# Sampled queries spread over all rows by a DMA through DRAM, and three of eight score sums on ScalarE

## The edit

The query rows of the 8 sequences are written to a DRAM scratch tensor right after the first key norm, and the loading queue reads one row for all 128 partitions into a query buffer, ahead of the page loads. The eight spreads on TensorE, their copies on ScalarE and the copy `q_smp` on VectorE go. The sums of sequences 0, 2 and 4 are made by ScalarE, 32 copies of 64 columns with an accumulator each; VectorE keeps 1, 3 and 5 in new places, and 6 and 7 where they were. The count of finished sums is kept per buffer.

```diff
@@ -260,6 +260,7 @@
         qk_flat = qk_t[:, :, :, :].rearrange("p a h n -> p (a h n)")
+        q_scr = nc.dram_tensor("q_scr", (DEC, AW), F32, kind="Internal").ap()
         xe = qk_flat[:, 0:2 * D].rearrange("p (s n) -> p s n", s=2)
...
@@ -560,10 +559,19 @@
                     page(cache_k, j, j)
+                sp.wait_ge(q_out, l * 16 + 16)
+                sp.sem_inc(tick, 1)
+
+                def query(b, half):
+                    sp.dma_start(q_rep[:, half, :], q_scr[bass.ds(b, 1)].to_broadcast([P, AW])).then_inc(q_in[half], 16)
+
+                for half in range(2):
+                    query(half, half)
                 with sp.Fori(1, 4) as g:
                         sp.sem_inc(tick, 1)
+                        query(g * 2 + half, half)
                         for j in range(4):
...
@@ -571,7 +579,8 @@
                         page(cache_v, half * 4 + j, half * 4 + j)
-                sp.wait_ge(prod_read, l * 8 + 10)
+                for half in range(2):
+                    sp.wait_ge(prod_read[half], l * 4 + 5)
                 sp.sem_inc(tick, 1)
...
@@ -750,16 +759,6 @@

-                def spread(b):
-
-                    if b == 0:
-                        pe.wait_ge(q_smp_ok, l + 1)
-                        pe.wait_ge(conv_ok, l * 2 + 1)
-                    else:
-                        pe.wait_ge(rep_ok, l * DEC + b)
-                    pe.matmul(bank[7][:, :], ident[32:32 + DEC, 32 + b:33 + b].to_broadcast([DEC, P]), q_smp,
-                              start=True, stop=True).then_inc(rep_ps, 1)
-
                 def turn_u():
...
@@ -792,17 +790,13 @@
                 for i in range(2, TILES):
-                    qkv(i, range(KC // 2))
-                    spread(2 * i - 3)
-                    qkv(i, range(KC // 2, KC))
+                    qkv(i)
                     if i == 2:
                         means()
-                    spread(2 * i - 2)
                     turn_qk(i - 1)
                 variances()
-                spread(7)
                 turn_qk(TILES - 1)
...
@@ -1230,6 +1224,8 @@
                     dst = k_sample[at_l] if t == SAMPLE else k_prompt[at_l][:, t]
+                    if i == 0:
+                        act.dma_start(q_scr, qk_rows[0:DEC, 0, 0, :]).then_inc(q_out, 16)
                     act.dma_start(dst.rearrange("a p n -> (a p) n"), qk_rows[0:n, i % 2, 1, :]).then_inc(k_out[i % 2], 16)
...
@@ -1240,18 +1236,20 @@

-                def replicate(b):
-                    act.wait_ge(rep_ps, l * DEC + b + 1)
-                    if b >= 2:
-                        act.wait_ge(k_used, l * DEC + b - 1)
-                    act.activation(q_rep[:, b % 2, :], bank[7][:, :], ACT.Copy).then_inc(rep_ok, 1)
+                def score_sums(b):
+
+                    act.wait_ge(k_used, l * DEC + b + 1)
+                    for g in range(PAGES):
+                        for h in range(SUBS):
+                            row = qk_prod[:, b % 2, g, h * HD:(h + 1) * HD]
+                            act.activation(row, row, ACT.Copy, accum_out=sc_dec[:, g, b * SUBS + h:b * SUBS + h + 1])
+                    act.drain().then_inc(prod_read[b % 2], 1)

                 squares(1)
-                replicate(0)
                 rows_of_u()
-                replicate(1)
+                score_sums(0)
                 def squares_of_conv():
...
@@ -1263,15 +1261,13 @@
                         squares_of_conv()
-                    replicate(2 * i - 2)
                     keys_out(i - 1)
                     if i < 4:
-                        replicate(2 * i - 1)
+                        score_sums(2 * i - 2)
                 act.wait_ge(var_ps, l + 1)
                     .then_inc(std_ok, 1)
-                replicate(7)
                 keys_out(TILES - 1)
...
@@ -1401,8 +1397,8 @@
                             pool.wait_ge(page_in[half * 4 + j], l * 128 + g * 16 + 16)
-                        pool.wait_ge(rep_ok, l * DEC + g * 2 + (half + 1))
-                        pool.wait_ge(prod_read, l * DEC + g * 2 + (half + 1))
+                        pool.wait_ge(q_in[half], l * 64 + g * 16 + 16)
+                        pool.wait_ge(prod_read[half], l * 4 + g + 1)
                         pool.tensor_tensor(
...
@@ -1596,6 +1593,8 @@
                     v.drain()
+                    if i == 2:
+                        v.wait_ge(q_out, l * 16 + 16)
                     if i >= 2:
...
@@ -1649,7 +1648,7 @@
                                                qk_prod[:, b % 2, g, :].rearrange("p (h d) -> p h d", d=HD), AX, ALU.add)
-                    last.then_inc(prod_read, 1)
+                    last.then_inc(prod_read[b % 2], 1)

...
@@ -1675,8 +1674,6 @@
                 rows_norm(0)
-                v.tensor_copy(q_smp, qk_rows[0:DEC, 0, 0, :]).then_inc(q_smp_ok, 1)
-
                 tt(qk_new, qk_rows[0:DEC, 0, 0, :], qk_rows[0:DEC, 0, 1, :], ALU.mult)
...
@@ -1686,19 +1683,16 @@
                 rows_norm(1)
+                score_sums(1)
                 convolve_two(2, 1, 2)
                 rows_norm(2)
-                score_sums(0)
-                score_sums(1)
+                score_sums(3)
                 convolve_two(2, 2, 3)
                 rows_norm(3)
-                score_sums(2)
-                score_sums(3)
+                score_sums(5)
                 centre()
                 rows_norm(4)
-                score_sums(4)
-                score_sums(5)
                 inverse_of_conv()
```

More of the change, by code:

```diff
@@ L284, in hybrid_step @@
         su_rows = w_last[:, 0:2 * AW].rearrange("p (s n) -> p s n", s=2)
-        q_smp = v_rows[32:32 + DEC, SAMPLE, :]
         sc_dec = sb("sc_dec", [P, PAGES, DEC * SUBS])
@@ L381, in hybrid_step @@
         k_out = [sem("k_out0"), sem("k_out1")]
-        q_smp_ok = sem("q_smp_ok")
+        q_out = sem("q_out")
         qkt_ps = sem("qkt_ps")
         qkt_ok = sem("qkt_ok")
-        rep_ps = sem("rep_ps")
-        rep_ok = sem("rep_ok")
-        prod_read = sem("prod_read")
+        q_in = [sem("q_in0"), sem("q_in1")]
+        prod_read = [sem("prod_read0"), sem("prod_read1")]
         s_ps = sem("s_ps")
@@ L738, in qkv @@
                     if i == TILES - 1:
-                        pe.wait_ge(rep_ok, l * DEC + 6)
+                        pe.wait_ge(conv_ok, l * 2 + 1)
                         mm = pe.matmul(bank[7][0:1, 0:1], ones[:, 0:1], ones[:, 0:1], start=True, stop=True)
@@ L773, in _ @@
                 qkv(1)
-                spread(0)
                 turn_u()
@@ L859, in sampled_scores @@
                     pe.wait_ge(dec_in, l + 1)
+                    pe.wait_ge(prod_read[0], l * 4 + 5)
                     pe.sem_inc(tick, 1)
@@ L888, in sampled_values @@
                     mm.then_inc(v_used, 1)
-                pe.wait_ge(rep_ok, l * DEC + DEC)
                 scores(0)
@@ L1491, in _ @@
             v.wait_ge(start_in, 16)
-            v.sem_inc(prod_read, 2)
+            for half in range(2):
+                v.sem_inc(prod_read[half], 1)
             v.memset(u_t[:, :, 0:BUF], 0.0)
```

## The program it belongs to

```python
def diff_attend(q, k, v, q_pos, k_pos, lam):
    s = jnp.einsum('bqhd,bkhd->bhqk', q, k) * (HEAD_DIM ** -0.5)
    s = jnp.where(k_pos[None, :] <= q_pos[:, None], s, -jnp.inf)
    p = jax.nn.softmax(s, axis=-1)
    p = p.reshape(B, N_HEADS, 2, Tq, Tk)
    a = p[:, :, 0] - lam * p[:, :, 1]
    return jnp.einsum('bhqk,bkhe->bqhe', a, v)
...
q, k, v, u = project(h, w_in[l], q_norm_g[l], k_norm_g[l], pos_s)      # 8 sampled rows
k_past = cache_k[l, page_table].reshape(DB, past, N_SUB, HEAD_DIM)
att = diff_finish(diff_attend(q, concat(k_past, k), concat(v_past, v), pos_s, kpos_s, lam), ...)
u_ext = jnp.concatenate([state_conv[l], u], axis=1)
cnv = conv_branch(u_ext, conv_w[l], conv_b[l], conv_ln_g[l], conv_ln_b[l])   # 31 taps
```

## Where the time went without the edit

| what | value |
|---|---|
| median of three runs | 1486.23 us |
| the profiled execution | 1480.33 us |
| its span on the core | 1478.5 us |
| TensorE (PE) matmuls busy | 1292.9 us, 87% |
| VectorE (DVE) busy | 629.9 us, 43% |
| ScalarE (ACT) busy | 230.2 us, 16% |
| GpSimd (POOL) busy | 152.7 us, 10% |
| share of the chain that ended last: PE / DVE / DVE's queue / DMA | 59% / 22% / 8% / 4% |
| GpSimd's page products, 16 in two layers | 74.0 us, 4641 ns each |

### Profiler output for the unedited kernel

One profiled execution on the slowest core, in us unless ns is written; L12 is line 12 of the kernel. 1 busy time (PEld: TensorE's weight loads), 2 busy tenths in 40 slices (PEclk: granted clock), 3 DMA queues, 4 the chain that ended last, 5 costly groups with the idle time before them and its releaser, 6 DMA issues.

```text
span 1478.5 us, 14974 instructions
## 1 busy us (share of the span) xinstructions
PE 1292.9 (87%) x4622; PEld 608.7 (41%) x4622; DVE 629.9 (43%) x1268; ACT 230.2 (16%) x738; POOL 152.7 (10%) x79
## 2 busy tenths in 40 slices
PE   4999986899589999999568999767994899999993
PEld 3444444445344444444143444444452344444441
DVE  4669996641561110111047699966326510111100
ACT  2011333321100000000010222333211000000000
POOL 0002231000000111100100022400000001101001
PEclk9999996799789999999869999878996899999997
DMA  9501233474285999999870022325824759999973
GB/s 297 217 1 52 94 97 114 116 289 180 102 316 177 342 386 372 392 385 314 261 252 0 1 80 86 103 89 145 342 112 140 268 195 378 387 371 378 383 260 94
DMA packets 102123, 316.78 MB, mean 214 GB/s; under 512 B 10552, under 2 KB 11122, under 8 KB 101980
## 3 DMA queue, kind: packets, MB, share of 16 engines
q1 hardware_dynamic: 88576, 276.91, 50.5%
q0 software_dynamic: 8000, 24.26, 7.2%
q10 hardware_dynamic: 5468, 14.64, 2.6%
HBM read 292.75 MB, written 31.74 MB: 219 GB/s over the span
## 4 chain that ended last, share of the span: by engine, by line
PE 59%; DVE 22%; DVEq 8%; issue 4%; DMA 4%; SPq 1%; ACT 0%; POOLq 0%; POOL 0%; ACTq 0%
PE pair L1041 14%; PE pair L1068 11%; PE bank L1041 11%; PE pair L947 8%; DVE conv L1572 5%; PE pair L691 4%; PE bank L651 4%; DVEq L1590 4%; DVE conv L1588 3%; DVE ring L1472 2%; DMA x_rows<-qk_t,rows_g 2%; DVE sc_dec L1650 2%; DVE u_t L1472 1%; PE pair L820 1%; PE pair L823 1%
## 5 line engine op out<-in xcount | busy, mean ns | idle before, releaser
L1041 PE MATMUL pair<-ring,probs 128*128 128x512 f32 (+1 forms) x384 | 162.1, 608 | 1.9 <-DVE probs L1472 1.9
L1472 DVE TENSOR_TENSOR probs<-bank,vec_g 128x512 f32<-128x512 f32 x52 | 33.5, 686 | 303.0 <-PE bank L651 303.0
L1041 PE MATMUL bank<-ring,probs 128*128 128x512 f32 (+1 forms) x352 | 145.5, 607 | 0.0
L732 PE MATMUL pair<-ring,feat 128*128 128x512 f32 (+1 forms) x320 | 135.2, 595 | 1.6 <-ACT v_rows L1214 1.6
L1068 PE MATMUL pair<-ring,v_rows 128*128 128x512 f32 (+1 forms) x320 | 126.9, 594 | 1.9 <-DVE qk_t L2037 1.9
L691 PE MATMUL pair<-feat,ring 128*128 128x512 f32 x256 | 119.6, 630 | 8.9 <-DVE u_t L1472 8.0
L1406 POOL TENSOR_TENSOR w_last<-x 128x2048 f32<-128x2048 f32 x16 | 74.0, 4641 | 376.4 <-ACT x L1247 271.0
L1588 DVE SCALAR_TENSOR_TENSOR conv<-u_t,conv_w,conv 128x512 f32<-128x512 f32 x120 | 105.7, 922 | 5.1 <-issue 0.8
L1433 POOL DMA_INDIRECT x_rows<-qk_t,rows_g x32 | 49.6, 1551 | 509.6 <-DVE qk_t L2037 461.1
L1572 DVE SCALAR_TENSOR_TENSOR conv<-u_t,conv_w,conv 128x512 f32<-128x512 f32 x120 | 90.2, 752 | 17.2 <-issue 13.2
L2037 DVE TENSOR_SCALAR qk_t<-pair,gate 128x512 f32<-128x512 f32 x26 | 19.5, 751 | 168.5 <-PE pair L1074 90.8
(11 more groups left out here) (275 smaller groups left out, 1538.5 us busy)
## 6 DMA issues: line engine op xcount, KB each, us to landing
ring<-in_w_gate SPq DMA_DIRECT2D x24, 2048.0 KB, 20.8
ring<-in_w_up SPq DMA_DIRECT2D x22, 2048.0 KB, 22.0
ring<-in_w_down SPq DMA_DIRECT2D x20, 2048.0 KB, 11.5
ring<-in_w_in SPq DMA_DIRECT2D x10, 2048.0 KB, 14.2
x<-in_cache_k SPq DMA_DIRECT2D x64, 256.0 KB, 2.9
x<-in_cache_v SPq DMA_DIRECT2D x64, 256.0 KB, 2.9
feat<-in_w_down SPq DMA_DIRECT2D x8, 2048.0 KB, 20.9
w_last<-in_w_gate SPq DMA_DIRECT2D x6, 2048.0 KB, 16.1
```

What stands on the lines that cost most here:

```text
L732: mm = pe.matmul(dst[j][rows_at(t, j), :], feat[:, k, cols(t)], ring[:, j, k * AW:(k + 1) * AW], start=(k == 0), stop=(k == KC - 1))
L1041: mm = pe.matmul(bank[2 + 2 * b + j][rows, :], xe_t[:, b, k, rows], slots[s][:, k * F:(k + 1) * F], start=(k == 0), stop=(k == KC - 1))
L1472: return v.tensor_tensor(out, in0, in1, op)
```

## Forecast, written ahead of the run

VectorE was taken to set the end, with TensorE nearly full. Per layer, 13 us more holding against some 8 us removed gave net 5 us, 10 to 11 us in all: 1497 us, range 1484 to 1509.

## Measured

New time over old: 1.0116, so slower.

The changed kernel took 1503.69 us (median of four runs, 1500.67 to 1505.84) beside 1486.25 us for the kernel before on the same chip; the ratio is 1.0116, with a 95% interval of 1.0098 to 1.0135. It is slower by 17.4 us. The profiled execution took 1502.52 us with a span of 1500.6 us.

The account below looks back on a forecast made before the run.

Parts of the forecast that it names:

- The mechanism forecast: Convolution on VectorE: seven GpSimd products per layer fall into its steps, near 29 us of holding instead of 15.6 us.
- those that read two SBUF operands: VectorE beside a GpSimd product: operations reading two SBUF operands don't advance, while the reduces that sum scores aren't held.
- some 8 us per layer: VectorE's path up to the first softmax: total time the change was to remove, some 8 us per layer.
- 0.7 for the query copy: VectorE's path: the query copy goes, about 0.7 us per layer.
- 2.4 for one sequence's sums ahead of the last norm: VectorE ahead of the last key norm: one sequence's four reduces go, 2.4 us per layer.
- 3.8 behind it: VectorE between the sums' start and the softmax: about 3.8 of 8.1 us go, the reciprocal running beside transposes and scores.
- 1.2 for a hold at the first softmax: VectorE's first softmax step: its hold by a GpSimd product goes, 1.2 us per layer.

## Looking back

### Why the prediction was right

**The main cause.** The forecast was 1497 us (1484 to 1509), slower than before; measured were 1503.69 us against 1486.25 us. The change is slower because it moved GpSimd's page products beside VectorE's convolution steps, which stand still while a product runs. The mechanism forecast was seven products per layer inside convolution steps, at about 4.2 us each, 13 us more holding than before up to the last key norm. Measured in the first layer: seven products ran inside the steps, the three groups of convolution steps grew from 54.9 to 73.8 us, and two key norms lost holds of 2.6 us each, which makes 13.6 us. With the products cut to an eighth of their columns the changed kernel took 1458.97 us instead of 1503.69 us, with its loads, copies and sums in place.

**Which operations are held.** The prediction said: those that read two SBUF operands. With the accumulator of one channel group in PSUM and the other in SBUF, steps beside a product took 0.76 us and 4.2 to 4.6 us in turn; with both in PSUM, and some of TensorE's turns moved to free the banks, no step was longer than 0.76 us and the kernel took 1464.61 us. The reduces, with one SBUF operand, weren't held either; in the kernel before, where some of them ran beside products, the longest of the first layer took 687 ns (minimum, median and maximum in ns):

```profile
L1650 DVE TENSOR_REDUCE sc_dec<-w_last x32: 674/676/687, 168.5 to 237.6; 128x8 f32<-128x512 f32 x32
```

The Trainium skill, page "SBUF — State Buffer", section "Who interferes with whom", says the same as a rule: a VectorE instruction with two SBUF inputs contends with a GpSimd instruction that reads SBUF, and one with at most one SBUF input, outside VectorE's two-port modes, doesn't. The traces agree on both halves: a step with two SBUF operands took up to 5.08 us instead of 0.75 us, and steps from PSUM and reduces kept their time.

**What the change gave back was over-estimated.** The prediction counted some 8 us per layer: 0.7 for the query copy, 2.4 for one sequence's sums ahead of the last norm, 3.8 behind it, since the reciprocal would then run beside transposes and scores, and 1.2 for a hold at the first softmax. Measured in the first layer: 0.4, 1.3, 0.2 and 1.5 us, together 3.4. The step that failed is that of 3.8 us. The reciprocal needs the variance, which TensorE and ScalarE make from the centred rows. ScalarE's last row of it, before and, under it, after:

```profile
216.08 0.26 ACT L1272 ACTIVATE ring<-pair,const 128x8 f32<-128x8 f32 x1
```

```profile
231.52 0.26 ACT L1269 ACTIVATE ring<-pair,const 128x8 f32<-128x8 f32 x1
```

It ends 9.5 us after the centring before (206.83 to 216.34 us) and 9.3 us after the change (222.46 to 231.78 us). With the sums gone VectorE waited 4.76 us for it, and the reciprocal started 4.75 us after the last norm instead of 4.96. Likewise the sums ahead of the norm lay partly in a wait for the column means of the convolution: 0.75 us of waiting came in their place, and with one more sequence's sums moved from there behind the last norm, VectorE waited 3.42 us and no change in the time could be told (1501.33 us). These two terms are 2 x (3.6 + 1.1) = 9.4 us of over-counted gain, more than the 6.7 us between the forecast of 1497 us and 1503.69 us. Taken together, the 13.6 us held and the 3.4 us given back would make the change 20.4 us slower in two layers; the two profiled executions lie 22.2 us apart and the medians 17.4 us, so a rest of two or three microseconds isn't explained.

**Which half did it.** The queries by DMA with all sums left on VectorE took 1488.30 us, not distinguishable from before; the sums on ScalarE with the spreads left on TensorE 1491.99 us, 0.5% slower; both together 1.2%. Each half lets products start at another time, and only with both did three of them fall into the first group of steps.

**What the change removed was real, but hidden.** With short products in both kernels the change makes the kernel 19.4 us faster (1478.40 to 1458.97 us). Before, TensorE was as full as VectorE in this stage, busy without a gap from 120 to 195 us, so taking the spreads off it can show only once VectorE isn't held. In the changed kernel with full products VectorE set the stage, and TensorE waited 4.66, 6.78 and 4.03 us for it in the first layer.

**What is faster than both kernels.** The changed kernel with the two accumulators in PSUM took 1464.61 us, 0.984 of before, and 1467.28 us (0.987) in a second set. With the products on VectorE itself it took 1473.71 us: two of them took VectorE 4.49 us, where each had held it for 4.2 us.

### What to carry to other kernels

Before work is handed to GpSimd or its start is moved earlier, look at what VectorE does at that moment: beside a step with two SBUF operands a 4.5 us product cost VectorE 4.2 us, beside reduces or steps that read PSUM nothing. An accumulator that a free PSUM bank can hold removed the conflict here without moving work to another engine, at the same 0.75 us a step. And a term taken off an engine's order of work counts only if no other engine's result is awaited right behind it: look for that engine's finish time, not only for the gap.

### What the runs showed of the hardware

A product on GpSimd took 4.5 us beside PSUM steps (9.01 us for two) and up to 5.06 us beside SBUF steps, so GpSimd lost some 0.5 us of a product at most, while VectorE lost 4.2 us, nearly the whole of it. The same product took 2.2 us on VectorE. A copy of 64 columns in SBUF with an accumulator on ScalarE, together with reading the accumulator out, comes every 0.24 us (136.60, 136.84, 137.08 us in the changed kernel's timeline), so the 32 of a sequence take 7.8 us against 2.46 us for VectorE's four reduces. A query row of 2 KB read for all 128 partitions (256 KB written) landed 3.4 us after its issue in the median of 16.
